# Mixer layer on eight cores: input preparation, residual loads and gates placed differently in five blocks

## The diff under test

Five things are done. (1) In blocks 0 and 1, `prep_sq` 0 goes ahead of V and `prep_xn` 0 right behind it; `prep_sq` 1 goes ahead of A1(B, 3), `prep2` 0 behind A1, `prep_sq` 2 there too, `prep2` 1 and `prep_xn` 2 behind A2(B, 3); tile 3's square opens the GB loop. In blocks 2 and 3, `prep_xn` of tile j + 1 stands behind `prep2` of tile j, and the first tile's square and `xn` stand behind C_step 2 and 3 of the block before. (2) The first three residual loads (`first_c`) go ahead of V in j = 2 of blocks 2 to 4 and ahead of `newconv` in block 1; in the last block its own tiles are loaded at the start. (3) In the last block V follows A2(B, 1), and output work is reordered around the last C steps. (4) `gate_ada` makes both gates with one group of 16 matmuls: `lgx` has the prompt's vector in columns 0 to 63 and the sample vectors in 64 to 127. The prompt gate comes out on partitions 0 to 63 and is copied by two DMAs on SP to 64 to 127. (5) The sample's output tile, its residual and its gate lie on partitions 64 to 127.

```diff
-    gate_s = A("gate_s", [64, D], F32)
+    gate_s = A("gate_s", [128, D], F32)
-    lgp = A("lgp", [128, 8, 128], BF16)
-    lgs = A("lgs", [128, 8, 16, 4], BF16)
+    lgx = A("lgx", [128, 8, 128], BF16)
...
 
     def C_load(B, i, spare=None):
         ti, P, kind = B.tiles[i]
+        R = slice(64, 128) if kind == "s" else slice(0, 128)
         src = x_s[0:64, :] if kind == "s" else x_p[(B.t0 + ti) * 128:(B.t0 + ti + 1) * 128, :]
         if spare is None:
             rc = nxt("xc", NXC)
             xt, xr = xc[rc], ("xc", rc)
         else:
             xt, xr = xa[spare], ("xa", spare)
-        load("sp", xt[0:P, :], src, xr)
+        load("sp", xt[R, :], src, xr)
         cst[(B.i, i)] = [(xt, xr)]
...
-                    ii = pe.matmul(bk.t[0:P, :], lhsT=yT[B.y][:, k, ti * 128:ti * 128 + P], rhs=wout_bf[:, n, k, :],
+                    ii = pe.matmul(bk.t[R, :], lhsT=yT[B.y][:, k, ti * 128:ti * 128 + P], rhs=wout_bf[:, n, k, :],
-        gr = [("gate_" + kind, n) for n in range(2)]
+        gr = [("gate_" + kind, n) for n in range(2)] + [("gate_h", n) for n in range(2)]
-        ss, rs = st[0:P, 0:1], st[0:P, 1:2]
+        ss, rs = st[:, 0:1], st[:, 1:2]
-        op("pool", lambda e: e.tensor_tensor(out=rs, in0=rs, in1=mhalf[0:P, 0:1], op=ALU.pow),
+        op("pool", lambda e: e.tensor_tensor(out=rs, in0=rs, in1=mhalf[:, 0:1], op=ALU.pow),
...
     def gate_ada():
-        for kind, lhs, g, P in (("p", lgp[:], gate_p, 128), ("s", lgs[:].rearrange("p k s i -> p k (s i)"), gate_s, 64)):
-            for n in range(2):
-                bk = nbank()
-
-                def fn(pe, bk=bk, n=n, lhs=lhs, P=P):
-                    for k in range(8):
-                        ii = pe.matmul(bk.t[0:P, :], lhsT=lhs[:, k, :], rhs=wada[n][:, k, :],
-                                       start=(k == 0), stop=(k == 7))
-                    return ii
-                op("pe", fn, r=[("wada", n), "lg" + kind], w=[bk.res])
-                op("dve", lambda e, bk=bk, n=n, g=g, P=P: e.tensor_tensor(
-                    out=g[0:P, n * 512:(n + 1) * 512], in0=bk.t[0:P, :], in1=g[0:P, n * 512:(n + 1) * 512], op=ALU.add),
-                   r=[bk.res, "bg_" + kind], w=[("gate_" + kind, n)])
+        for n in range(2):
+            bk = nbank()
+            sl = slice(n * 512, (n + 1) * 512)
+
+            def fn(pe, bk=bk, n=n):
+                for k in range(8):
+                    ii = pe.matmul(bk.t[:, :], lhsT=lgx[:, k, :], rhs=wada[n][:, k, :],
+                                   start=(k == 0), stop=(k == 7))
+                return ii
+            op("pe", fn, r=[("wada", n), "lgx"], w=[bk.res])
+
+            def fd(e, bk=bk, sl=sl):
+                e.tensor_tensor(out=gate_s[64:128, sl], in0=bk.t[64:128, :], in1=gate_p[64:128, sl], op=ALU.add)
+                return e.tensor_tensor(out=gate_p[0:64, sl], in0=bk.t[0:64, :], in1=gate_p[0:64, sl], op=ALU.add)
+            op("dve", fd, r=[bk.res, "bg_p"], w=[("gate_s", n), ("gate_h", n)])
+            op("sp", lambda e, sl=sl: e.dma_start(out=gate_p[64:128, sl], in_=gate_p[0:64, sl]),
+               r=[("gate_h", n), ("gate_s", n)], w=[("gate_p", n)], dma=True)
 
     def wblk_ops():
         op("pool", lambda e: e.tensor_copy(out=Wblk[:], in_=wsb_f[:].rearrange("p (h i) -> p h i", i=4)
...
             ii = e.tensor_copy(out=ssamp[j][:, :, 0:2], in_=st_sb[:, j, :, :])
         return ii
     op("dve", fh, r=["st_sb"], w=["ssampH"])
-    op("dve", lambda e: e.tensor_copy(out=lgp[:], in_=silucT[:, :, 0:1].to_broadcast([128, 8, 128])),
-       r=["silucT"], w=["lgp"])
-    op("dve", lambda e: e.tensor_copy(out=lgs[:], in_=silucT[:, :, 1:17].unsqueeze(3).to_broadcast([128, 8, 16, 4])),
-       r=["silucT"], w=["lgs"])
+
+    def fl(e):
+        e.tensor_copy(out=lgx[:, :, 0:64], in_=silucT[:, :, 0:1].to_broadcast([128, 8, 64]))
+        return e.tensor_copy(out=lgx[:, :, 64:128].rearrange("p k (s i) -> p k s i", i=4),
+                             in_=silucT[:, :, 1:17].unsqueeze(3).to_broadcast([128, 8, 16, 4]))
+    op("dve", fl, r=["silucT"], w=["lgx"])
     ada_half(0)
     prep3(B0, range(0, 4), "both")
     ada_half(1)
...
     def late_loads_2(g):
         load("sp", gate_p[:], bada_g.partition_broadcast(128), "bg_p", g)
-        load("sp", gate_s[:], bada_g.partition_broadcast(64), "bg_s", g)
         load("sp", gf_bc[:], g_final.partition_broadcast(128), "gf_bc", g)
         load("sp", gv_bc[:], g_v.partition_broadcast(64), "gv_bc", g)
         load("sp", bv_bc[:], b_v.partition_broadcast(64), "bv_bc", g)
...
         npv = len(PV.tiles) if PV is not None else 0
         last = NX is None
         late = b < 2
+
+        def first_c():
+            for i in range(min(NXC, npv)):
+                C_load(PV, i)
+
+        if last:
+            for i in range(len(B.tiles)):
+                C_load(B, i, i)
         for j in range(4):
             if not late:
-                nxp(prep_xn, j)
                 if j < 2:
                     nxp(prep_load, j + 2)
+            if late and j == 3:
+                nxp(prep_sq, 1)
             A1(B, j)
             if not late:
                 nxp(prep_sq, j + 1)
             elif j == 3:
-                nxp(prep_xn, 0)
+                nxp(prep2, 0, "act")
+                nxp(prep_xn, 1)
                 if b == 1:
-                    nxp(prep_load, 2)
-                nxp(prep_sq, 1)
+                    nxp(prep_load, 3)
+                nxp(prep_sq, 2)
             if j < 2 and cq:
                 C_s3(*cq.pop(0))
                 if cq:
...
             A2(B, j)
             if not late:
                 nxp(prep2, j, "act")
+                nxp(prep_xn, j + 1)
             if b == 0 and j == 0:
                 late_loads_1([("spadB", 0)])
             if b == 1 and j == 0:
                 wblk_ops()
             if b == 0 and j == 1:
                 wt_ops()
-            if j == 2:
+            if j == 2 and b > 1:
+                first_c()
+            if late and j == 2:
+                nxp(prep_sq, 0)
+            if j == (1 if last else 2):
                 V(B)
                 if b == 0:
                     bias2_ops()
-                if late:
-                    nxp(prep_sq, 0)
+            if late and j == 2:
+                nxp(prep_xn, 0)
+                if b == 1:
+                    nxp(prep_load, 2)
             if late and j == 3:
-                nxp(prep2, 0, "act")
-                nxp(prep_xn, 1)
-                if b == 1:
-                    nxp(prep_load, 3)
-        newconv(B)
+                nxp(prep2, 1, "act")
+                nxp(prep_xn, 2)
+        if not late and N2 is not None:
+            for i in range(2):
+                prep_load(N2, i)
         if b == 1:
             gate_ada()
             for q in range(NXC):
                 S.alias(("xc", q), [("wada", 0), ("wada", 1), ("wada", 2), ("xa", 4), ("xa", 5)])
             for q in range(NOB):
                 S.alias(("o", q), [("wada", 0), ("wada", 1), ("wada", 2), ("xa", 4), ("xa", 5)])
-        if not late and N2 is not None:
-            for i in range(2):
-                prep_load(N2, i)
-        for i in range(min(2, npv)):
-            C_load(PV, i)
-        if last:
-            for i in range(len(B.tiles)):
-                C_load(B, i, i)
+            first_c()
+        newconv(B)
         for j in range(4):
             if not late and not last:
                 prep3(NX, [2 * j, 2 * j + 1])
-            if late and j < 2:
-                nxp(prep_sq, 2 + j)
-            if late and j == 2:
-                nxp(prep2, 3, "act")
-                prep3(NX, range(0, 4), "both")
-            if late and j == 3:
-                prep3(NX, range(4, 8), "both")
+            if late and j == 0:
+                nxp(prep_sq, 3)
+            if late and j >= 2:
+                prep3(NX, range(4 * j - 8, 4 * j - 4), "both")
             GB(B, j)
             if late and j < 2:
-                nxp(prep2, 1 + j, "act")
-                nxp(prep_xn, 2 + j)
+                nxp(prep2, 2 + j, "act")
+                if j == 0:
+                    nxp(prep_xn, 3)
                 if b == 1:
                     prep_load(N2, j)
             if j < npv and not (last and j == npv - 1):
-                C_step(PV, j, (PV, j + 2) if j + 2 < npv else None)
+                C_step(PV, j, (PV, j + NXC) if j + NXC < npv else None)
+            if j == 2 and N2 is not None and b > 0:
+                prep_sq(N2, 0)
             if j == 3 and N2 is not None and b > 0:
-                prep_sq(N2, 0)
-            if last and j >= 2 and cq:
-                C_s3(*cq.pop(0))
-                if cq:
-                    C_s2(*cq[0])
+                prep_xn(N2, 0)
         if b == 0:
             for k in range(8):
                 S.alias(("yT", 1, k), [("wada", 3), ("xa", 6), ("xa", 7)])
             late_loads_2([("win", 22)])
         if last:
-            C_mm(PV, npv - 1, 0, 8)
-            C_s1(PV, npv - 1)
```

(9 more changed lines are left out.)

18 lines of the change are left out of this document (11 added, 7 removed).

## The computation

```python
mod = silu(c) @ w_ada + b_ada;  shift, scale, gate = split(mod)
h = rms_norm(x, g_norm) * (1 + scale) + shift
h_a, b_a, c_a, z_a, u_b, v_b, z_b = split(h @ w_in)
s = c_a * h_a;  y_a = b_a * causal_conv3(s, conv_w) * silu(z_a)        # last 2 rows of s are a state output
v_n = layer_norm(v_b, g_v, b_v)                                        # an output for the sample rows
y_b = u_b * (tril(w_s) @ v_n + b_s, in chunks of 128) * silu(z_b)
y = rms_norm(x + gate * (concat(y_a, y_b) @ w_out), g_final)
```

## The kernel as it stood

| | |
|---|---|
| device time, 3 runs | 382.27, 382.86, 387.53 us; median 382.86 |
| the profiled execution | 383.04 us |
| its span, slowest core (core 7) | 381.5 us; the other cores 374.6 to 381.1 |
| PE busy | 306.8 us (80%) |
| DVE, ACT, POOL busy | 186.0, 123.9, 107.9 us |
| mean granted clock of PE, by core | 0.949 (core 7) to 0.967 |
| L677, L697, L674 on DVE, one instruction | 1.23, 1.30 (mean), 0.68 us |

### Its profile

The page is one execution under the profiler, slowest core; times in us unless marked ns, Lnnn a source line. Parts: engine busy times, 40 slices in busy tenths (PEclk is TensorE's granted clock), DMA queues, the critical chain, the costliest instruction groups (busy, mean ns, idle before and its releaser), DMA issues.

```text
span 381.5 us, 5616 instructions; the slowest of 8 cores (374.6 to 381.5 us)
## 1 busy us (share of the span) xinstructions
PE 306.8 (80%) x1808; PEld 156.6 (41%) x1808; DVE 186.0 (49%) x346; ACT 123.9 (32%) x215; POOL 107.9 (28%) x150
## 2 busy tenths in 40 slices
PE   0321797887799995999989999796899999989660
PEld 0221343333344442444445454343555457656220
DVE  0311143233443644244867844365753567755763
ACT  2411222054632206215426361234434224221121
POOL 5452622113414223113124442113320222221310
PEclk9999999896999999899999999989699999999895
DMA  6999999999999300253113106502160101307212
GB/s 155 198 174 160 172 167 202 213 200 172 185 158 162 128 2 7 85 212 111 55 58 110 57 2 165 187 2 111 55 221 1 29 0 69 125 2 277 96 64 116
DMA packets 13484, 44.50 MB, mean 117 GB/s; under 512 B 1744, under 2 KB 2128, under 8 KB 12304
## 3 DMA queue, kind: packets, MB, share of 16 engines
q0 software_dynamic: 6176, 21.24, 31.0%
q1 hardware_dynamic: 7280, 22.91, 17.8%
HBM read 51.28 MB, written 8.85 MB: 158 GB/s over the span
## 4 chain that ended last, share of the span: by engine, by line
PE 50%; DMA 16%; DVE 12%; issue 9%; ACT 6%; POOL 5%; DVEq 1%; SPq 0%; ACTq 0%; POOLq 0%
PE pb L467 27%; PE pb L659 12%; DMA wv_bf<-wv_l 11%; PE pb L564 5%; PE pb L709 2%; DMA xc<-x_p 2%; DMA xa<-x_p 2%; PE pb L393 2%; DVE ob L677 2%; DVE st L570 1%; POOL win_bf L344 1%; ACT junk L368 1%; ACT vn_bf L582 1%; POOL stat L575 1%; PE pb L613 1%
## 5 line engine op out<-in xcount | busy, mean ns | idle before, releaser
L467 PE MATMUL pb<-hT,win_bf 128*128 128x512 bf16 (+3 forms) x960 | 184.8, 352 | 2.6 <-DMA win_bf<-win_l 1.2
L467 PEld LDWEIGHTS pb<-hT,win_bf 128*128 128x128 bf16 x960 | 95.0, 100 | 86.5 <-issue 14.6
L659 PE MATMUL pb<-wout_bf,yT 128*128 128x512 bf16 (+1 forms) x272 | 64.5, 393 | 5.5 <-POOL yT L633 3.0
L679 ACT ACTIVATE junk<-ob 128x1024 bf16<-128x1024 f32 (+1 forms) x17 | 18.0, 1057 | 88.5 <-DVE ob L677 69.2
L633 POOL TENSOR_TENSOR yT<-tmp,tmp 128x512 bf16<-128x512 f32 (+3 forms) x20 | 24.0, 1201 | 75.6 <-DVE tmp L623 52.6
L659 PEld LDWEIGHTS pb<-wout_bf,yT 128*128 128x128 bf16 (+1 forms) x272 | 26.4, 101 | 37.5 <-issue 10.3
L527 POOL TENSOR_TENSOR yT<-tmp,tmp 128x512 bf16<-128x512 f32 (+3 forms) x20 | 23.0, 1151 | 61.3 <-DVE tmp L522 46.1
L393 PE MATMUL pb<-ident,xn 128*128 128x128 bf16 (+1 forms) x136 | 13.0, 253 | 33.2 <-DVE xn L379 27.5
L508 DVE SCALAR_TENSOR_TENSOR tmp<-spad,pv,tmp 128x512 f32<-128x512 f32 (+2 forms) x40 | 26.7, 667 | 21.1 <-ACT tmp L501 13.2
L564 PE MATMUL pb<-wv_bf,hT 128*128 128x512 bf16 (+1 forms) x136 | 32.0, 394 | 2.2 <-DMA wv_bf<-wv_l 2.2
L604 DVE TENSOR_TENSOR tmp<-pb,tmp 128x512 f32<-128x512 f32 (+3 forms) x20 | 11.9, 596 | 38.5 <-ACT tmp L603 36.8
(11 more groups left out here) (79 smaller groups left out, 236.9 us busy)
## 6 DMA issues: line engine op xcount, KB each, us to landing
y_p<-ob SPq DMA_DIRECT2D x16, 512.0 KB, 2.7
xc<-x_p SPq DMA_DIRECT2D x14, 512.0 KB, 4.9
wada<-wada_l POOLq DMA_DIRECT2D x6, 1024.0 KB, 30.8
xa<-x_p POOLq DMA_DIRECT2D x10, 512.0 KB, 34.0
win_bf<-win_l POOLq DMA_DIRECT2D x10, 512.0 KB, 38.8
xa<-x_p SPq DMA_DIRECT2D x8, 512.0 KB, 4.5
wout_bf<-wout_l POOLq DMA_DIRECT2D x2, 1024.0 KB, 58.9
win_bf<-win_l POOLq DMA_DIRECT2D x4, 256.0 KB, 25.4
```

Of the source, the lines that this page charges most:

```text
L467: ii = pe.matmul(bk.t[:, 0:B.N], lhsT=win_bf[:, m, k, :], rhs=hT[B.h][:, k, 0:B.N], start=(k == 0), stop=(k == 7))
L659: ii = pe.matmul(bk.t[0:P, :], lhsT=yT[B.y][:, k, ti * 128:ti * 128 + P], rhs=wout_bf[:, n, k, :], start=(k == 0), stop=(k == 7))
L679: op("act", lambda e: e.activation(out=junk[0:P, :], in_=o[0:P, :], func=AF.Square, accum_out=st[0:P, 0:1]), r=[ores], w=[sres, "junk"])
```

## On the chip

New time over old: 0.9357, so faster.

| | before | after |
|---|---|---|
| device time, 3 runs | 382.27, 382.86, 387.53; median 382.86 us | 358.81, 359.67, 360.02; median 359.67 us |
| ratio | | 0.9357, 95% interval 0.9241 to 0.9472 |
| span of the profiled execution | 381.5 us (core 7; cores from 374.6) | 358.5 us (core 3; cores from 354.5) |
| PE busy | 306.8 us (80%) | 295.0 us (82%) |
| DVE, ACT, POOL busy | 186.0, 123.9, 107.9 us | 188.6, 123.3, 106.0 us |

The forecast was 357.5 us, its range 353 to 367. It is faster by 6.4%, and 2.2 us slower than forecast. PE is busy 11.8 us less and waits less: 3.6 us are the 16 matmuls that the gates no longer need, and most of the rest is time in which matmuls ran slowly behind a wait.

The account below looks back on a forecast made before the run. TensorE (PE) was taken to set the pace, so time is won by fewer matmuls or waits. Gains of 4.8 + 4.5 + 1.4 + 4.1 + 6.2 + 4.5 = 25.5 us from 383.0 gave 357.5, range 353 to 367.

Parts of the forecast that it names:

- part 1, block 0: Block 0: squares ahead of V leave waits of 1.1 and 2.45 us instead of 4.15 and 2.11; gain 4.8 us.
- parts 1 and 2, block 1: Block 1: squares ahead of V gain 0.9, 16 gate matmuls instead of 32 gain 3.6; altogether 4.5 us.
- block 2: head 1.4, loads 4.1: Block 2: early xn 0 removes the head's 1.50 us wait, gain 1.4; earlier residual loads gain 4.1 us.
- block 3's head: Block 3's head: 7.2 us of wait and slow matmuls shrink to 1.0; gain 6.2 us (4 to 7.2).
- last block, to the span's end: Last block: earlier residual loads and DVE work gain 4.0, V a step earlier 0.5; together 4.5 us (2.5 to 6).
- bank wait: Block 2: PE's 2.41 us wait for a PSUM bank goes; other cores show it between 0 and 2.4 us.
- the walk: The prediction's step-by-step timing of engines through the blocks, such as block 0's second wait of 2.45 us at tile 1.
- Rival (b): Block 1: gate copies land late or SP stands at them, C_s1(0) some 2 us behind; 361 us, chance 0.09.
- the lag: End of block 2: DVE and ACT some 5 us behind PE because of late residual loads; expected to go.
- (a): Whole kernel: the waits move more than they go; low bounds give 367, the middle 362 us; chance 0.22.
- (c): Whole kernel: denser matmuls lower the granted clock to 0.83, 61 us more, a time of 419 us; chance 0.03.
- (d): Whole kernel: nothing is gained, as all stalls are formed again; chance 0.04.

Follow-up runs that it names:

- the second trace: The changed kernel run again with its order of instructions unchanged, beside the kernel before on another chip: 358.71 us, ratio 0.9352.

## Review

### Why the prediction was nearly right, and where it was off

By milestones of PE on the slowest cores (before core 7, after core 3), gain forecast and measured:

| step | forecast | measured |
|---|---|---|
| up to V of block 0 | 0 | -1.5 |
| part 1, block 0 | 4.8 | 43.98 - 38.82 = 5.2 |
| parts 1 and 2, block 1 | 4.5 | 79.85 - 75.10 = 4.75 |
| block 2: head 1.4, loads 4.1 | 5.5 | 66.65 - 60.85 = 5.8 |
| block 3's head | 6.2 | 59.95 - 54.16 = 5.8 |
| last block, to the span's end | 4.5 | 63.14 - 60.16 = 3.0 |
| sum | 25.5 | 23.0 |

At the medians of the eight cores the five blocks gained 3.7, 5.2, 3.3, 6.2 and 2.0 us. The 5.5 of block 2 is thus true of the slowest cores alone, as the prediction said of its bank wait. That the sum came so near is in part chance. Block 0 took 35.4 to 38.8 us in two traces of the changed kernel, for one, two or no groups of slow matmuls, and the 5.2 above compares two cores that both had a slow group in V.

**Block 0.** Transposes came behind waits of 1.02 and 2.45 us, where 1.1 and 2.45 were forecast, each 1.4 us later on the clock because V started later. The second wait moved to tile 1 as the walk had it, and its slow group came (5.30 for 3.62); in the second trace it came on four of eight cores. This was the best part of the working: it followed the chain of the tile behind the one that was helped.

**Block 1.** The second group waited 3.80 us, in the forecast's "3 to 4". The gate matmuls took 5.30 us, not 4.8. Alone the squares gave 1.1 us on core 7's measure (79.85 to 78.77) against 0.9, the gates 3.0 at the medians and 3.5 level by level against 3.6.

**The gate copies.** SP and DVE timelines of the changed kernel:

```profile
152.63 2.75 SPq L722 DMA_DIRECT2D gate_p<-gate_p  x2
```

```profile
161.60 0.69 DVE L676 TENSOR_TENSOR ob<-pb,gate_p 128x512 f32<-128x512 f32 x1 [2.07 <-PE pb L660]
```

The copies, 128 KB each, landed 2.2 us after issue, the second near 157, and their reader, at 161.60, had waited for PE. Rival (b) fell. The terms from the earlier trace rows (3.5 to 4.9 us to landing) were too long. The Trainium skill's DMA: Bandwidth & Descriptors (Anatomy of one DMA) gives some 2.0 us of fixed cost, for a DMA of the GpSimd queue. The trace agrees for these two copies, which SP issued; the loads of the next paragraph took far longer.

**Blocks 2 and 3.** No L679 waited for a DMA on this core: its 2.6 us of idle time ahead of 15 instructions are all ended by DVE's own L677. This is so although the same loads take longer, 7.2 us in the median from issue to landing where the earlier trace rows have 4.9: they start early enough. Head of block 2: none for 0 to 1; head of block 3: 1.34 for 1.0. The kernel with the loads alone shows them as the root of the lag. The prediction took block 3's 6.2 us for the lag and `xn` together; the loads alone give 5.1 of it at the medians, and `xn` adds 1.1 to that.

**The last block** is the term that was mis-sized, by 1.5 us: 3.0 for 4.5. Three steps of it failed.
- V a step earlier was to leave 0.8 us of wait for its bank in place of 1.10 and a small stall (0.29), a gain of 0.5. The wait is 1.73, a loss of 0.3: two output tiles (L701 at 305.78 and 309.87) stand on DVE ahead of the statistics, where I had counted one. Taking one away gave 1.2 us back, and V in its old place has the same sum of waits. This is 0.8 of the 1.5.
- The residual loads and DVE's work up to the last C_s1 gave 3.7 us where the walk had 4.0. The `yT` wait went from 3.02 to 0.97 and its slow group (8.49) to 7.07.
- The chain from the last C_s1 to the end was called unchanged. It took 11.67 us (369.83 to 381.5) and takes 12.02 (346.48 to 358.5). The last C_s1 starts 1.7 us behind PE's end, where it was 1.5.

The kernel with the loads alone takes 39.2 us for block 4 and 20.6 from the last 32 matmuls to the end, the changed kernel 39.5 and 20.8. So the early V and the new order of the output steps together add nothing to what the loads give there; the output order was not tried alone. PE's work ended at 344.8 and not near 342; 1.5 us of that is the start, the rest mostly this block.

**The start.** 1.5 us are no part of the change as far as the traces show: V starts, as `wv` lands, between 66.9 and 69.4 us on the cores of the changed kernel and between 67.4 and 69.0 before, and the slowest core of the profiled execution is the one where it was latest. A forecast for the slowest of eight cores has to allow for that, and the range did.

**The rivals.** (a), that more waits move than go, happened in small in the last block; it would have given 362. (c) fell: the mean granted clock rose, from 0.949 to 0.967 up to 0.973 to 0.978, with PE 82 to 83% busy on all eight cores. All eight cores have 1.00 in all three windows above, with PE busy 19.3 to 20.0 us of 20. The Trainium skill's TensorE: Matmul & The Clock Gate (the limiter under Seeing it yourself) gives 13/16 of the clock once three cores of a die run dense matmuls; this trace does not agree. (d) fell by the time itself.

### What to carry to other kernels

When a wait for one item of a loop is cured, write out at once the chain of the next item: in three places of this kernel a wait opened there (2.45 us behind one of 4.15, 3.80 for 4.64, 1.65 for 1.34). In two of them the rest of the gain came when both items were served early. In the third it did not, since the engines that serve them had no time. A DMA issue that stands in an in-order queue behind a store that waits for its data can be the root of waits at the head of the next block; look at what is ahead of a late load in its queue before looking at the load. On several cores price a wait by the slowest core without it, not by its length.

### What the runs showed of the hardware

- Whether PE is slow behind a wait depends on more than the wait's length. Behind 1.02, 1.34 and 1.65 us nothing was lost in any trace here. Behind 2.11 us in the kernel before the next 16 matmuls took 5.30 us on four cores and 3.62 on the four others, so the prediction's price for such a wait holds for some of the cores. Behind 2.45 us they took 5.05 to 5.30 us instead of 3.62 on all eight cores of the changed kernel's first trace, but on four of eight in its second. Behind 2.68 us the next 32 took 7.04 and 6.83 on two cores and 5.36, as undisturbed, on the six others of the same execution. The loss comes mostly in steps of 1.7 us: block 0 of the changed kernel takes 37.1 or 38.8 us, as V's 32 matmuls behind the wait for `wv` took 7.07 or some 8.7, and in its second trace also 35.4 us, with no slow group.
- A copy of 64 partitions from SBUF to SBUF in two DMAs (128 KB each) landed 2.2 us after issue; the 512 KB residual loads of the same queue took 7.2 in the median.
